# Moving the split activations by 16 bytes and writing gate and up as three 256-column products

### What does this kernel compute?

```python
D_MODEL, SEQ, DEPTH, D_FF = 1024, 256, 2, 2816

def _swiglu(x, w_in, w_out):
    gate, up = jnp.split(x @ w_in, 2, axis=-1)
    return (jax.nn.silu(gate) * up) @ w_out

def second_block(x, ...):
    for l in range(DEPTH):
        h = h + HALF * _swiglu(_rmsnorm(h, ffn1_norm[l]), ffn1_w_in[l], ffn1_w_out[l])
        xn = _rmsnorm(h, mix_norm[l])
        z = xn @ w_in[l]
        ...
        h = h + u @ w_out[l]
        h = h + HALF * _swiglu(_rmsnorm(h, ffn2_norm[l]), ffn2_w_in[l], ffn2_w_out[l])
    return _rmsnorm(h, final_norm)
```

### What was edited?

`h_split` grows by 256 columns, and all but the stages of kind `lin4` (where the activations are the stationary operand) keep the split activations four fp32 elements, 16 bytes, further on in it. The feed-forward steps that kept the corrections apart now use `gate_up`: for each chunk the three 256-column products follow one another into one half of a bank, gate in one half and up in the other, in the two banks of `FRONT` by turns. The copies of the corrections on ScalarE and the sums on VectorE are gone with their buffers and semaphores; SiLU and the product read PSUM.

```diff
+H_SHIFT = 4
+UNSHIFTED = ('lin4',)
...
-        h_split = sb("h_split", 2 * KC * TOK, F32R)
+        h_split = sb("h_split", 2 * KC * TOK + TOK, F32R)
...
-        h_sides = h_split[:, :].rearrange("p (j e t) -> p j e t", e=2, j=KC)
-        hi3, lo3 = h_sides[:, :, 0], h_sides[:, :, 1]
+        def h_of(kind):
+            at = 0 if kind in UNSHIFTED else H_SHIFT
+            h_sides = h_split[:, at:at + 2 * KC * TOK].rearrange("p (j e t) -> p j e t", e=2, j=KC)
+            return h_sides[:, :, 0], h_sides[:, :, 1]
...
                 for i in range(2):
                     half_wait(q + i, turn * 6)
                     w = (q + i) % SLOTS
                     for k in range(KC):
-                        ins = mm3(half(b, i), whi3[w][:, k, :], wlo3[w][:, k, :], hi3[:, k, :], lo3[:, k, :],
+                        ins = mm3(half(FRONT[f % 2], i), whi3[w][:, k, :], wlo3[w][:, k, :], hi3[:, k, :], lo3[:, k, :],
                                   k == 0, k == KC - 1)
-                    ins.then_inc(half_used, 1)
-
-            def gate_up_apart(st, q, hh, turn=0):
-                if hh == 2:
-                    pe.wait_ge(front_taken, st.front + 1)
-                elif hh > (2 if st.ffn else OPEN + 1):
-                    pe.wait_ge(sides_summed, turn * 2 + (st.apart + hh - 2))
-                for i in range(2):
-                    pe.wait_ge(hi_ready, turn * 6 + (q + i + 1))
-                    w, b = (q + i) % SLOTS, sides(hh)[i]
-                    for k in range(KC):
-                        mm(bank[b][:, :], whi3[w][:, k, :], h_split[:, k * 512:(k + 1) * 512], k == 0, False, True)
-                    half_wait(q + i, turn * 6)
-                    for k in range(KC):
-                        ins = mm(half(b, 1), wlo3[w][:, k, :], hi3[:, k, :], False, k == KC - 1, True)
                     ins.then_inc(half_used, 1)
...
-                    gate_up_apart(st, q + 6 * s + 2, 2 * s + 1, turn)
-                    gate_up_apart(st, q + 6 * s + 4, 2 * s + 2, turn)
+                    gate_up(st, q + 6 * s + 2, 2 * s + 1, turn)
+                    gate_up(st, q + 6 * s + 4, 2 * s + 2, turn)
...
                     with act.Fori(0, FFN_STEPS - 1) as turn:
-                        corrections(1, 3, turn)
+                        gate(1, 3, turn)
                         hi(q + 6, turn)
-                        gate_apart(1, turn)
                         hi(q + 7, turn)
-                        corrections(2, 5, turn)
-                        hi(q + 8, turn)
-                        gate_apart(2, turn)
-                        for i in range(9, 12):
+                        gate(2, 5, turn)
+                        for i in range(8, 12):
                             hi(q + i, turn)
...
                     with dve.Fori(0, FFN_STEPS - 1) as turn:
-                        sum_sides(1, turn)
+                        product(1, turn)
+                        split(1, turn, q + 2)
                         lo(q + 6, turn)
-                        gated_apart(1, turn, q + 2)
                         lo(q + 7, turn)
-                        sum_sides(2, turn)
+                        product(2, turn)
                         lo(q + 8, turn)
-                        gated_apart(2, turn, q + 7)
+                        split(2, turn, q + 7)
```

More of the change, by code:

```diff
@@ L97, in __init__ @@
         self.post, self.update, self.ffn, self.branch = at["post"], at["update"], at["ffn"], at["branch"]
-        self.scaled, self.apart = at["scaled"], at["apart"]
+        self.scaled = at["scaled"]
 class Counter:
@@ L135, in make_plan @@
 def make_plan():
-    at = dict(tile=0, half=0, turn=0, sums=0, front=0, norm=0, pre=0, post=0, update=0, ffn=0, branch=0, scaled=0, apart=0)
+    at = dict(tile=0, half=0, turn=0, sums=0, front=0, norm=0, pre=0, post=0, update=0, ffn=0, branch=0, scaled=0)
     plan = []
@@ L157, in add @@
         if kind == "ffn":
-            at["front"] += 2 - HALVES
-            at["apart"] += HALVES - 2 if st.ffn else HALVES - 1 - OPEN
-            st.apart -= 0 if st.ffn else OPEN - 1
+            at["front"] -= 0 if st.ffn else OPEN - 1
+            st.front -= 0 if st.ffn else OPEN - 1
         at["tile"] = n
@@ L376, in build, with h_after @@
         y3, sq3 = tiles(y), tiles(sq)
-        h_sides = h_split[:, :].rearrange("p (j e t) -> p j e t", e=2, j=KC)
-        hi3, lo3 = h_sides[:, :, 0], h_sides[:, :, 1]
+        def h_of(kind):
+            at = 0 if kind in UNSHIFTED else H_SHIFT
+            h_sides = h_split[:, at:at + 2 * KC * TOK].rearrange("p (j e t) -> p j e t", e=2, j=KC)
+            return h_sides[:, :, 0], h_sides[:, :, 1]
+        def h_after(st):
+            return h_of(PLAN[PLAN.index(st) + 1].kind)
         rings = [r[:, :].rearrange("p (h k c) -> p h k c", h=2, k=KC) for r in ring]
@@ L431, in build @@
         hidden_hi, hidden_ready = sem("hidden_hi"), sem("hidden_ready")
-        corr_copied, sides_summed, hidden_made = sem("corr_copied"), sem("sides_summed"), sem("hidden_made")
         h_full = sem("h_full")
@@ L463, in build @@
         x_t, opened_silu, opened = (carve(4096 + 2048 * i, 8, TOK) for i in range(3))
-        corr, summed = carve(2048, 2, 2, TOK), carve(3072, 2, 2, TOK)
-        def sides(hh):
-            return (6, 7) if hh % 2 else (4, 5)
         def silu_at(hh):
             return slice(hh % 2 * TOK, (hh % 2 + 1) * TOK)
-        def both_banks(hh):
-            b = sides(hh)[0]
-            return banks[:, b * 512:(b + 2) * 512].rearrange("p (g e t) -> p g e t", g=2, e=2)
         conv_z = carve(0, 24, TOK)
@@ L652, in opening @@
                 ready = wait_h(st)
+                hi3, lo3 = h_of(st.kind)
                 for k in range(KC):
@@ L695, in first_tile, with gate_up @@
                 low_part(KC - 1).then_inc(half_used, 2)
[L697 to L702, removed]
+            def gate_up(st, q, hh, turn=0, first=False):
+                f = st.front + hh
+                hi3, lo3 = h_of(st.kind)
                 front_wait(f, turn * 2)
@@ L755, in ffn @@
                         down(st, q + 2 * OPEN + hh, hh)
-                    gate_up_apart(st, q + 3 * OPEN, OPEN)
+                    gate_up(st, q + 3 * OPEN, OPEN)
                 def pattern(s, turn=0, row=False):
-                    gate_up_apart(st, q + 6 * s + 2, 2 * s + 1, turn)
-                    gate_up_apart(st, q + 6 * s + 4, 2 * s + 2, turn)
+                    gate_up(st, q + 6 * s + 2, 2 * s + 1, turn)
+                    gate_up(st, q + 6 * s + 4, 2 * s + 2, turn)
                     if row:
-                        pe.wait_ge(sides_summed, st.apart + 2 * s + 1)
                         row_turn()
@@ L776, in ffn @@
                         pattern(1, turn)
-                gate_up(st, q + 6 * FFN_STEPS - 4, HALVES - 1, to=sides(HALVES - 1)[0])
+                gate_up(st, q + 6 * FFN_STEPS - 4, HALVES - 1)
                 down(st, q + 6 * FFN_STEPS - 2, HALVES - 2)
@@ L816, in out_linear @@
             def out_linear(st):
+                hi3, lo3 = h_of("lin4")
                 if st.rhs == "conv_y":
@@ L1518, in open_norm @@
             def open_norm(st):
+                hi3, lo3 = h_after(st)
                 act.wait_ge(x_landed, 16)
@@ L1624, in ffn, with gate @@
                 q = st.half
-                def gate(hh, j, turn=0, to=None):
-                    f, a = st.front + (hh if to is None else 1), silu_at(hh)
+                def gate(hh, j, turn=0):
+                    f, a = st.front + hh, silu_at(hh)
                     act.wait_ge(half_used, turn * 6 + (q + j + 1))
-                    if to is not None:
-                        act.wait_ge(hidden_made, st.apart + hh - 2)
-                    elif not (isinstance(turn, int) and f < 2):
+                    if not (isinstance(turn, int) and f < 2):
                         act.wait_ge(front_taken, turn * 2 + (f - 1))
[L1633 to L1641, removed]
+                    fn(silu_t[:, a], half(FRONT[f % 2], 0), ACT.Silu).then_inc(silu_ready, 1)
                 if st.ffn:
@@ L1648, in ffn @@
                     opened_gates(st)
-                    corrections(OPEN, 3 * OPEN + 1)
-                    advance(q + 3 * OPEN + 3)
-                    gate_apart(OPEN)
+                    gate(OPEN, 3 * OPEN + 1)
                     advance(q + 3 * OPEN + 5)
@@ L1654, in ffn @@
                     for s in range(0 if st.ffn else OPEN // 2, FFN_STEPS - 1):
-                        corrections(2 * s + 1, 6 * s + 3)
-                        advance(q + 6 * s + 6)
-                        gate_apart(2 * s + 1)
+                        gate(2 * s + 1, 6 * s + 3)
                         advance(q + 6 * s + 7)
-                        corrections(2 * s + 2, 6 * s + 5)
+                        gate(2 * s + 2, 6 * s + 5)
                         if ROW_STEP.get(rows_made.made) == s:
                             row_copy()
-                        advance(q + 6 * s + 8)
-                        gate_apart(2 * s + 2)
```

(40 more changed lines are left out.)

### What did one profiled run look like?

How to read it: one execution, slowest core, us unless ns; L and a number is a source line. 1 busy time by engine, 2 the same in 40 slices (tenths; PEclk the granted TensorE clock), 3 DMA queues, 4 the chain that set the end, 5 groups by cost and what they waited for, 6 DMA issues and landing times.

```text
span 2357.1 us, 44764 instructions
## 1 busy us (share of the span) xinstructions
PE 2296.6 (97%) x16568; PEld 2040.9 (87%) x16568; DVE 1750.5 (74%) x2782; ACT 1277.3 (54%) x1949; POOL 30.5 (1%) x71
## 2 busy tenths in 40 slices
PE   7999999999999999999999999999999999999998
PEld 7888988888888768888889998988888899989887
DVE  6898889887988777767667675766676676857666
ACT  5456464454445566446446573654464466646444
POOL 0000000000000000000000000000000000000000
PEclk9999999999999999999999999999999999999999
DMA  8897859977988315765555441555555554515553
GB/s 330 294 330 247 314 196 320 314 252 285 326 315 287 111 61 185 236 201 165 189 187 183 146 156 45 170 186 188 191 174 189 190 174 131 165 39 178 197 188 124
DMA packets 131445, 480.66 MB, mean 204 GB/s; under 512 B 14720, under 2 KB 14896, under 8 KB 130912
## 3 DMA queue, kind: packets, MB, share of 16 engines
q1 hardware_dynamic: 128448, 467.62, 58.4%
q0 software_dynamic: 2848, 10.93, 1.4%
HBM read 477.41 MB, written 1.07 MB: 203 GB/s over the span
## 4 chain that ended last, share of the span: by engine, by line
PE 85%; DVE 5%; ACT 4%; issue 3%; DMA 2%; SPq 0%; DVEq 0%; ACTq 0%; POOLq 0%; POOL 0%
PE bank L604 84%; DMA ring<-weights 2%; ACT work L1456 1%; ACT w_hi L1456 1%; PE bank L633 1%; DVE w_lo L2124 1%; DVE y L2158 1%; ACT h_split L1456 1%; DVE y L2314 1%; PE bank L1259 0%; DVE work L2557 0%; DVE x L2319 0%; ACT y L1456 0%; DVE x L2418 0%; PE bank L895 0%
## 5 line engine op out<-in xcount | busy, mean ns | idle before, releaser
L604 PE MATMUL bank<-h_split,w_hi 128*128 128x256 f32 (+1 forms) x5344 | 1148.9, 335 | 11.6 <-DVE h_split L2204 3.9
L2124 DVE TENSOR_TENSOR w_lo<-ring,w_hi 128x1024 fp32r<-128x1024 f32 x715 | 870.9, 1222 | 332.0 <-ACT w_hi L1456 330.7
L1456 ACT ACTIVATE w_hi<-ring 128x1024 fp32r<-128x1024 f32 x726 | 766.2, 1058 | 608.7 <-PE bank L604 506.1
L604 PEld LDWEIGHTS bank<-h_split,w_hi 128*128 128x128 f32 x5344 | 900.2, 191 | 102.2 <-issue 7.2
L604 PE MATMUL bank<-h_split,w_lo 128*128 128x256 f32 x3896 | 747.8, 283 | 0.5 <-DVE w_lo L2124 0.5
L604 PEld LDWEIGHTS bank<-h_split,w_lo 128*128 128x128 f32 x3896 | 612.1, 191 | 25.3 <-DVE w_lo L2124 0.9
L1456 ACT ACTIVATE work<-bank 128x512 f32<-128x512 f32 (+1 forms) x266 | 154.6, 586 | 323.2 <-PE bank L604 292.1
L604 PE MATMUL bank<-w_hi,act_hi 128*128 128x512 f32 x704 | 275.5, 391 | 0.2 <-DVE act_lo L2226 0.2
L604 PE MATMUL bank<-w_lo,act_hi 128*128 128x512 f32 x704 | 275.0, 391 | 0.0
L604 PE MATMUL bank<-w_hi,act_lo 128*128 128x512 f32 x704 | 274.0, 389 | 0.0
L2158 DVE CUSTOM_DVE_ANT_0 y<-ring,v_first 128x1024 f32<-128x1024 f32 x160 | 189.3, 1219 | 1.8 <-DMA ring<-weights 1.7
(11 more groups left out here) (227 smaller groups left out, 1558.7 us busy)
## 6 DMA issues: line engine op xcount, KB each, us to landing
ring<-weights SPq DMA_DIRECT2D x886, 512.0 KB, 4.9
work<-cmp POOLq DMA_DIRECT2D x8, 512.0 KB, 6.6
sq<-rows POOLq DMA_DIRECT2D x6, 512.0 KB, 7.3
work<-lora POOLq DMA_DIRECT2D x2, 1024.0 KB, 6.0
x<-x_in SPq DMA_DIRECT2D x1, 1024.0 KB, 5.7
out<-y SPq DMA_DIRECT2D x2, 512.0 KB, 2.6
const_sb<-consts POOLq DMA_DIRECT2D x1, 726.0 KB, 8.4
v_first<-c_in SPq DMA_DIRECT2D x1, 512.0 KB, 3.7
```

The costliest lines, as they stand in the source:

```text
L604: return nc.tensor.matmul(out, lhsT, rhs, start=start, stop=stop, skip_group_check=skip)
L1456: return nc.scalar.activation(out, in_, f, bias=bias, scale=scale, **kw)
L2124: tt(w_lo[q % SLOTS][:, :], ring[n % RING][:, c * HALF:(c + 1) * HALF], w_hi[q % SLOTS][:, :].bitcast(F32), ALU.subtract).then_inc(halves_ ...
```

### What were the times without the change?

| what | before |
|---|---|
| median of three runs | 2357.99 us |
| span of the profiled execution | 2357.1 us |
| TensorE matmul busy (PE) | 2296.6 us, 97% |
| TensorE weight loads (PEld) | 2040.9 us, 87% |
| VectorE busy (DVE) | 1750.5 us, 74% |
| ScalarE busy (ACT) | 1277.3 us, 54% |
| granted TensorE clock, mean | 0.996 of full speed |
| DMA, mean over the span | 204 GB/s |

### What did the forecast say?

TensorE, 97% busy, was taken to bound the kernel; -39 us on 2448 changed chunks and -39 us on 1440 others gave 2280 us. Keeping about 60 of the 78 us gave 2295 us, range 2262 to 2387.

### What happened to the run time?

The kernel now needs 0.74% more time.

The change makes the kernel slower: 2377.12 us (median of four runs, 2372.82 to 2379.71) against 2357.51 us for the kernel before in the same comparison, a ratio of 1.0074 with a 95% interval of 1.0061 to 1.0086. The forecast was 2295 us.

What follows compares the result with a forecast made beforehand.

Steps and rivals of the forecast that it cites:

- That TensorE bounds the kernel, and that relieving ScalarE and VectorE is worth next to nothing: Where the change acts: TensorE, 97% busy, sets the time; copies and sums leaving ScalarE and VectorE gain next to nothing.
- That three products cost 360 ns in place of 349, some 27 us: On the 2448 changed chunks: three 256-column products alone, in the old place, cost 11 ns more each, +27 us.
- That the shift takes the cost of beginning away, so that a chunk falls to 333 ns: On the 2448 changed chunks: with the 16-byte shift each costs about 333 ns, 16 ns less, -39 us.
- two reads that get in each other's way at round addresses: In TensorE's products: weights and activations both begin at round addresses and their reads interfere; assumed, unproven by any row.
- That the 1440 chunks that were three products already gain 27 ns each, 39 us: On 1440 chunks already made of three products: the shift takes 27 ns off each, another -39 us.
- the strongest way to the other side: Shift does nothing, third product start per chunk paid in full: 2385 us; slower by over 0.2% was given 0.33.

### Why was the prediction wrong?

**The main cause.** A chunk of gate and up had two products, one of 512 and one of 256 columns, 349 ns together. Now it has three of 256, and with the shift these took 356 ns in every step that followed the down products without a gap. Each product that TensorE begins costs time beyond its columns (256 columns took 119 ns and 512 took 230), and the change adds one such beginning to 2448 chunks. Of the 19.5 us between the two profiled spans 15.8 lie between the feed-forwards' first and last down products. With the three products and no shift the kernel took 34.8 us more than before (2392.99 against 2358.21 us), and a chunk took 360 ns where it had taken 349. The shift gave back about 15 us of that, so that 19.6 were left. What part of a beginning is the product's and what part is its weight load's was not separated: loads went from 16568 to 19016 with the products.

**That TensorE bounds the kernel, and that relieving ScalarE and VectorE is worth next to nothing: right.** They lost 80 and 86 us of work, and the kernel with all of that gone, but without the shift, was 34.8 us slower.

**That three products cost 360 ns in place of 349, some 27 us: right in size, as far as it went.** Between the first and the last down products of the eight feed-forwards the three products without the shift cost 26.0 us. Another 7.9 us came outside those stretches. There lie 224 of the changed chunks, ahead of each feed-forward's first down product, some 2.5 us; and TensorE's waits for low weights, over the whole kernel, went from 4.2 to 6.8 us, in good part because the new order asks for them at once, where a step had begun with eight products of the high weights. The prediction has no term for this wait. How the rest is made up was not followed.

**That the shift takes the cost of beginning away, so that a chunk falls to 333 ns: this is the step that failed.** It rested on an assumption about two reads that get in each other's way at round addresses, which no row showed, and it took for granted that the cost would then be gone everywhere. The shift does work on that cost, but unevenly. With it a chunk took 340, 350 or 356 ns, in one projection still 360, and never 333. Which of these steady rhythms it takes is settled at the head of a run of products and lasts to the end of the run: when an extra product was put at the head of each step, 268 columns of it left 340 ns a chunk, 272 columns 356. In the changed kernel the feed-forwards' gate and up follow the down products without a gap, and there it was 356 in every step, the worst of the three. So these chunks gained 4 ns by the shift, not 27, and stayed 7 above the 349 of before.

**That the 1440 chunks that were three products already gain 27 ns each, 39 us: wrong by the same step.** They gained 4 to 20 ns where they gained, and not all of it reached the end. Shift alone, with the feed-forward's products left as they were, made the kernel 7.5 us faster (2350.72 against 2358.21 us), with 6.4 us of it outside the feed-forwards; with three products the shift was worth 4.3 us there (spans cut in the same way). Part of the gain went into waits, as the prediction had feared: for low weights TensorE waited 11.1 us in the changed kernel, 6.8 with the three products and no shift.

**That the strongest way to the other side was a shift without effect, at 2385 us: half right.** That case, run by itself, took 2393 us. What came in its place lies between: the shift works, and not enough to pay for the third product.

What is not settled is the mechanism below the rhythm. The traces show the rhythms, that they last, and that they depend on the head of a run and on the distance of the shift; that the stream and the weight load collide in SBUF is a reading of this, not shown. Moving the weights by the same 16 bytes gave 350 and 355 ns a chunk, which the simplest form of that reading (only the distance of the two counts) does not explain. Nor is the loss final: in the step with the 268 columns at its head the three products at 340 ns, extra product included, took 16.50 us where a whole step took 16.62 before and 16.83 after the change. A kernel with that rhythm in every step was not run.

### What carries over to other kernels?

Where TensorE is busy without a gap, count the products and not only their columns: here 256 columns cost 113 to 120 ns and 512 cost 226 to 232, so splitting a chunk's wide product cost it 11 ns without the shift and 7 with it, and the 166 us of work that this took off two other engines, which had time to spare, bought nothing. A gain seen at one place of a trace (340 ns in a projection) need not hold at another with the same instructions, since the rhythm of a run of products can be inherited from what came before it: read the start-to-start times at the very place that matters. And an assumption that carries the whole gain deserves its own small run before it carries a change.

### What did the runs show of the hardware?

- An fp32r product of 256 columns, each with a weight load of its own, begins 120.0 ns after the one before it, step after step, with unshifted activations; with shifted ones it settles in one of a few steady rhythms, 113.3, 116.7 or 118.7 ns on average (340, 350 and 356 for three), and in one projection at 120.0 still. The granted clock was 0.996 to 0.998 of the full 2.4 GHz in these traces. A difference of four columns in one product at the head (268 or 272) chose between 340 and 356 ns for the next 96 products.
- Behind the down products the benefit differs with the distance of the shift: 350 ns a chunk at 32 bytes, 353 at 8 and 64, 356 at 16 and 48, and 360 at 128, 256 and 512 bytes, as with none. Each distance but 16 bytes was seen in one feed-forward only.
- Wide streams lost by 16 bytes: 512 columns went from 230 to 232 ns in gate and up, and when the weights that the down products stream were moved, from mostly 226 to 227 ns to between 225 and 236.
- The Trainium skill's page "TensorE: Matmul & The Clock Gate" gives, under "Wait — 56ns, not 53.3ns?", N / 2.4 GHz plus about 2.5 ns from start to start, for which it states 215.7 ns at 512 columns; by its rule 256 columns would take an estimated 109 ns. The traces do not agree for these fp32r products: none here comes below 113 ns at 256 columns and 226 ns at 512 in a steady run.
- The Trainium skill's page "TensorE: Matmul & The Clock Gate", under "Step-by-step: what each phase is for", says that TensorE reads SBUF through two independent ports, one for the streamed operand and one for the weights. By that alone one would not expect the place of the streamed operand to matter; here 16 bytes of shift took a chunk from 360 ns to between 340 and 356 in most runs of products. Which part of the chip makes the difference no run shows.
